# Memory attention of a two-layer decoder: prompt heads and decoded sequences in one interleaved order

### What does this kernel compute?

```python
def mem_attend(xn, k, v, w_q, q_g, w_o):
    n, t, _ = xn.shape
    q = rmsnorm((xn @ w_q).reshape(n, t, H_MEM, HEAD_DIM), q_g) * HEAD_DIM ** -0.5
    s = jnp.einsum('nthd,nmhd->nhtm', q, k.astype(q.dtype)).astype(jnp.float32)
    p = jax.nn.softmax(s, axis=-1)
    o = jnp.einsum('nhtm,nmhd->nthd', p, v).reshape(n, t, -1)
    return o.astype(w_o.dtype) @ w_o
...
        xp = xp + mem_attend(rmsnorm(xp, norm_mem_g[layer]), mk, mv, mem_w_q[layer], mem_q_norm_g[layer],
                             mem_w_o[layer]).astype(xp.dtype)
        xs = xs + mem_attend(rmsnorm(xs, norm_mem_g[layer]), cache_mem_k[layer], cache_mem_v[layer],
                             mem_w_q[layer], mem_q_norm_g[layer], mem_w_o[layer]).astype(xs.dtype)
```

### What does the change do?

The scores of each prompt head get one of two PSUM banks and stay there: the copy of the scores to SBUF is gone, and the maxima and the exponentials read PSUM. Queries are read in place. The value tile is turned by PE transposes of the tile in place, where it was copied and multiplied by the identity. The loops over heads are written out. One fixed order per engine (`rest`) mixes heads and decoded sequences: the decoded scores stand behind the second head's scores and ahead of the first head's turned probabilities, and the decoded outputs stand in two halves between the later heads. A hook `between` in the side functions runs `early` before the last query head is normalised: the first head's scores, its value rows and maxima, and the zeroing of `m_qb`. The cached keys and values are fetched as before.

The bodies of the removed functions stand in the kernel above. The same three `between` lines are added to `side_pe` ahead of `sums(i)` and to `side_dve` ahead of `normed(i)`.

```diff
-        def side_act(act, w, layer, tile0, n0, cols, late):
+        def side_act(act, w, layer, tile0, n0, cols, late, between=None):
...
             for i in range(HM):
                 if late + i >= w.n:
+                    if between:
+                        between()
                     rates(i)
...
-        def att_act(act, st, tq, tv, rows_out):
...
-        def att_pe(pe, st, tk, rows_out):
...
-        def att_dve(dve, chain, st, bias, cat):
...
-        def after_att(eng, st):
...
-        def mdec_act(act, layer):
...
-        def mdec_pe(pe, layer):
...
+        (b_p0, b_p1, b_pt, b_v0, b_v1) = carve([2 * NM, 2 * NM, 2 * NM, NM, NM])
+        b_p, b_v = (b_p0, b_p1), (b_v0, b_v1)
+        b_nm, b_l = ([PMEM[:, 4 * k + 2 * i:4 * k + 2 * i + 2] for i in range(2)] for k in range(2))
+        b_mx, b_r = PMEM[:, 8:10], PMEM[:, 10:12]
+        class MemoryAct:
+            def __init__(self, act, st, layer):
+                self.act, self.st, self.layer = act, st, layer
+            def value_rows(self, i):
+                self.act.wait_ge(sem("att_vt"), self.st.at(i))
+                self.act.activation(b_v[i % 2], PS[:, 0, 0:NM], ACT.Copy).then_inc(sem("att_vr"), 1)
+            def exponentials(self, i):
+                self.act.wait_ge(sem("att_nm"), self.st.at(i))
+                for q in range(2):
+                    c = slice(q * NM, (q + 1) * NM)
+                    ins = self.act.activation(b_p[i % 2][:, c], PS[:, 4 + i % 2, c], ACT.Exp, bias=b_nm[i % 2][:, q:q + 1], accum_out=b_l[i % 2][:, q:q + 1])
+                ins.then_inc(sem("att_exp"), 1)
+            def turned(self, i):
+                self.act.wait_ge(sem("att_turned"), self.st.at(i))
+                self.act.activation(b_pt, PS[:, 6, 0:512], ACT.Copy).then_inc(sem("att_pt"), 1)
+            def decoded(self):
+                self.act.wait_ge(sem("mdec_nm"), self.layer + 1)
+                self.act.activation(m_p, PS[:, 1, 0:NM], ACT.Exp, bias=u_nm, accum_out=u_l).then_inc(sem("mdec_exp"), 1)
+            def rest(self):
+                self.exponentials(0)
+                self.value_rows(1)
+                self.exponentials(1)
+                self.decoded()
+                self.turned(0)
+                for i in (2, 3):
+                    self.exponentials(i)
+                    self.turned(i - 1)
+                    self.value_rows(i)
+                self.turned(3)
+        class MemoryPe:
+            def __init__(self, pe, st, layer, tiles):
+                self.pe, self.st, self.layer, self.tiles = pe, st, layer, tiles
+            def scores(self, i):
+                pe = self.pe
+                after_side(pe, self.layer, HM + i + 1)
+                if i > 1:
+                    pe.wait_ge(sem("att_exp"), self.st.at(i - 2))
+                for q in range(2):
+                    mm = pe.matmul(PS[:, 4 + i % 2, q * NM:(q + 1) * NM], BIG[:, MQ + i, q * P:(q + 1) * P], BIG[:, MK + i, 0:NM], start=True, stop=True)
+                mm.then_inc(sem("att_sc"), 1)
+            def value_rows(self, i):
+                pe = self.pe
+                if i:
+                    pe.wait_ge(sem("att_vr"), self.st.at(i - 1))
+                for k in range(2):
+                    mm = pe.transpose(PS[:, 0, k * P:(k + 1) * P], BIG[:, MV + i, k * P:(k + 1) * P], IDENT)
+                mm.then_inc(sem("att_vt"), 1)
+            def turned(self, i):
+                pe = self.pe
+                pe.wait_ge(sem("att_p"), self.st.at(i))
+                for k in range(2):
+                    for q in range(2):
+                        mm = pe.transpose(PS[:, 6, k * TP + q * P:k * TP + (q + 1) * P], b_p[i % 2][:, q * NM + k * P:q * NM + (k + 1) * P], IDENT)
+                mm.then_inc(sem("att_turned"), 1)
+            def outputs(self, i):
+                pe = self.pe
+                pe.wait_ge(sem("att_pt"), self.st.at(i))
+                pe.wait_ge(sem("att_vr"), self.st.at(i))
+                pe.wait_ge(sem("att_done"), i + (self.st.base + 1))
+                for k in range(2):
+                    mm = pe.matmul(PS[:, 7, 0:TP], b_v[i % 2][:, k * P:(k + 1) * P], b_pt[:, k * TP:(k + 1) * TP], start=(k == 0), stop=(k == 1))
+                mm.then_inc(sem("att_o"), 1)
+            def decoded_scores(self):
+                pe = self.pe
+                pe.wait_ge(sem("mdec_q"), self.layer + 1)
+                for b in range(NB):
+                    unit, full, arrived = mem_unit(self.layer, b)
+                    pe.wait_ge(full, arrived)
+                    for h in range(HM):
+                        at_ = b * HM * NS + h * NS
+                        mm = pe.matmul(PS[h * NS:(h + 1) * NS, 1, 0:NM], m_qb[:, at_:at_ + NS], unit[:, h * NM:(h + 1) * NM], start=(b == 0), stop=(b == NB - 1))
+                mm.then_inc(sem("mdec_sc"), 1)
+            def decoded_turned(self):
+                pe = self.pe
+                pe.wait_ge(sem("mdec_exp"), self.layer + 1)
                 for i in range(2):
+                    mm = pe.transpose(PS[:, 2, i * P:(i + 1) * P], m_p[:, i * P:(i + 1) * P], IDENT)
+                mm.then_inc(sem("mdec_turned"), 1)
+            def decoded_outputs(self, batches):
+                pe = self.pe
+                if batches[0] == 0:
+                    pe.wait_ge(sem("mdec_p"), self.layer + 1)
+                for b in batches:
+                    V = mem_unit(self.layer, b)[0][:, HM * NM:2 * HM * NM].rearrange("p (i h d) -> p i h d", i=2, h=HM)
+                    for i in range(2):
+                        for h in range(HM):
+                            at_ = b * 2 * HM * NS + (i * HM + h) * NS
+                            mm = pe.matmul(PS[h * NS:(h + 1) * NS, 3, 0:P], m_pz[:, at_:at_ + NS], V[:, i, h, :], start=(b == 0 and i == 0),
+                                           stop=(b == NB - 1 and i == 1))
+                    if b < SLOTS:
+                        mm.then_inc(ring_used, 1)
+                if batches[-1] == NB - 1:
+                    mm.then_inc(sem("mdec_o"), 1)
+            def decoded_back(self):
+                self.pe.wait_ge(sem("mdec_os"), self.layer + 1)
+                self.pe.transpose(PS[:, 1, 0:P], m_o, IDENT).then_inc(sem("mdec_back"), 1)
+            def early(self):
+                self.scores(0)
+                after_tiles(self.pe, self.tiles)
+                self.value_rows(0)
+            def rest(self):
+                self.scores(1)
+                self.value_rows(1)
+                self.decoded_scores()
+                self.turned(0)
+                self.outputs(0)
+                self.scores(2)
+                self.decoded_turned()
+                self.turned(1)
+                self.value_rows(2)
+                self.outputs(1)
+                self.scores(3)
+                self.decoded_outputs(range(0, 4))
+                self.turned(2)
+                self.value_rows(3)
+                self.outputs(2)
+                self.decoded_outputs(range(4, NB))
+                self.turned(3)
+                self.outputs(3)
+                self.decoded_back()
+        class MemoryDve:
+            def __init__(self, dve, chain, st, layer):
+                self.dve, self.chain, self.st, self.layer = dve, chain, st, layer
+            def maxima(self, i):
+                self.dve.wait_ge(sem("att_sc"), self.st.at(i))
+                self.chain(self.dve.tensor_reduce(b_mx, PS[:, 4 + i % 2, 0:512].rearrange("p (q k) -> p q k", q=2), AXX, ALU.max))
+                self.dve.tensor_scalar(b_nm[i % 2], b_mx, -1.0, None, ALU.mult).then_inc(sem("att_nm"), 1)
+            def probabilities(self, i):
+                self.dve.wait_ge(sem("att_exp"), self.st.at(i))
+                self.chain(self.dve.reciprocal(b_r, b_l[i % 2]))
+                for q in range(2):
+                    c = slice(q * NM, (q + 1) * NM)
+                    ins = self.dve.tensor_scalar(b_p[i % 2][:, c], b_p[i % 2][:, c], b_r[:, q:q + 1], None, ALU.mult)
+                ins.then_inc(sem("att_p"), 1)
+            def output(self, i):
+                self.dve.wait_ge(sem("att_o"), self.st.at(i))
+                self.dve.tensor_copy(HT[:, i, 0:TP], PS[:, 7, 0:TP]).then_inc(sem("att_done"), 1)
+            def decoded_queries(self):
+                self.dve.tensor_copy(own(m_qb, MQS), BIG[:, MQ:MQ + HM, TP:T].rearrange("p h (b t) -> p b h t", t=TS)).then_inc(sem("mdec_q"), 1)
+            def decoded_maxima(self):
+                self.dve.wait_ge(sem("mdec_sc"), self.layer + 1)
+                self.chain(self.dve.tensor_reduce(u_mx, PS[:, 1, 0:NM], AXX, ALU.max))
+                self.dve.tensor_scalar(u_nm, u_mx, -1.0, None, ALU.mult).then_inc(sem("mdec_nm"), 1)
+            def decoded_rows(self):
+                self.dve.wait_ge(sem("mdec_turned"), self.layer + 1)
+                self.dve.tensor_copy(own(m_pz, MPS), PS[:, 2, 0:2 * P].rearrange("p (k b t) -> p b k t", b=NB, t=TS)).then_inc(sem("mdec_p"), 1)
+            def early(self):
```

(92 more changed lines are left out.)

### Where does the old version spend its time?

How to read it: one execution, slowest core, us unless ns; L and a number is a source line. 1 busy time by engine, 2 the same in 40 slices (tenths; PEclk the granted TensorE clock), 3 DMA queues, 4 the chain that set the end, 5 groups by cost and what they waited for, 6 DMA issues and landing times.

```text
span 3212.9 us, 60407 instructions
## 1 busy us (share of the span) xinstructions
PE 3038.7 (95%) x23302; PEld 2916.1 (91%) x23302; DVE 1776.8 (55%) x2718; ACT 1407.5 (44%) x1897; POOL 57.3 (2%) x106
## 2 busy tenths in 40 slices
PE   7999997799799999999999998899789999999997
PEld 7999995598699999999999997699689999999997
DVE  5455555456565656566566675555465455454553
ACT  4344672347543333333344386455653333333332
POOL 0000000000000000000001000000000000000000
PEclk9999999899899999999999998999989999999999
DMA  6444429844445546555454445654354444444442
GB/s 234 149 157 146 152 96 378 317 155 174 157 172 189 191 169 201 179 178 201 160 202 163 158 146 188 233 188 163 138 173 168 170 157 170 157 168 163 165 165 100
DMA packets 100179, 569.47 MB, mean 177 GB/s; under 512 B 12194, under 2 KB 13346, under 8 KB 46034
## 3 DMA queue, kind: packets, MB, share of 16 engines
q1 hardware_dynamic: 87698, 520.02, 45.4%
q0 software_dynamic: 8896, 38.70, 3.6%
q10 hardware_dynamic: 3456, 8.91, 0.8%
HBM read 551.82 MB, written 15.76 MB: 177 GB/s over the span
## 4 chain that ended last, share of the span: by engine, by line
PE 90%; DMA 4%; DVE 2%; ACT 2%; issue 1%; SPq 1%; DVEq 0%; POOL 0%; ACTq 0%; POOLq 0%
PE ps L634 28%; PE ps L636 27%; PE ps L642 27%; DMA spare<-in_dil_v 3%; PE ps L1063 0%; DVE x_lo L593 0%; PE ps L1557 0%; SPq L2304 0%; DMA ring<-in_slc 0%; PE ps L2103 0%; DMA spare<-in_slc 0%; PE ps L1423 0%; DMA x<-in_ret_tab 0%; ACT x_hi L587 0%; DMA pages<-in_pages 0%
## 5 line engine op out<-in xcount | busy, mean ns | idle before, releaser
L606 ACT ACTIVATE w_hi<-ring 128x1024 fp32r<-128x1024 f32 (+1 forms) x842 | 856.5, 1037 | 850.6 <-PE ps L642 844.7
L614 DVE TENSOR_TENSOR w_lo<-ring,w_hi 128x1024 fp32r<-128x1024 f32 (+1 forms) x842 | 975.1, 1199 | 52.1 <-ACT w_hi L606 52.0
L634 PE MATMUL ps<-x_hi,w_hi 128*128 128x288 f32 (+1 forms) x4560 | 728.9, 302 | 58.8 <-DVE x_lo L593 30.5
L634 PEld LDWEIGHTS ps<-x_hi,w_hi 128*128 128x128 f32 x4560 | 650.7, 192 | 78.6 <-issue 70.5
L636 PE MATMUL ps<-x_lo,w_hi 128*128 128x288 f32 (+1 forms) x4560 | 709.4, 298 | 0.0
L642 PE MATMUL ps<-x_hi,w_lo 128*128 128x288 f32 (+1 forms) x4560 | 704.0, 296 | 2.0 <-DVE w_lo L614 2.0
L636 PEld LDWEIGHTS ps<-x_lo,w_hi 128*128 128x128 f32 x4560 | 647.4, 192 | 0.0
L642 PEld LDWEIGHTS ps<-x_hi,w_lo 128*128 128x128 f32 x4560 | 642.0, 190 | 2.4 <-DVE w_lo L614 2.4
L634 PE MATMUL ps<-hid_hi,w_hi 128*128 128x288 f32 x2048 | 314.9, 296 | 0.0
L636 PE MATMUL ps<-hid_lo,w_hi 128*128 128x288 f32 x2048 | 314.9, 296 | 0.0
L642 PE MATMUL ps<-hid_hi,w_lo 128*128 128x288 f32 x2048 | 314.9, 296 | 0.0
(11 more groups left out here) (429 smaller groups left out, 1930.2 us busy)
## 6 DMA issues: line engine op xcount, KB each, us to landing
ring<-in_mlp SPq DMA_DIRECT2D x256, 1024.0 KB, 4.8
ring<-in_ev_w_in SPq DMA_DIRECT2D x56, 1024.0 KB, 4.9
ring<-in_od_w_in SPq DMA_DIRECT2D x37, 1024.0 KB, 4.8
ring<-in_w_out SPq DMA_DIRECT2D x32, 1024.0 KB, 4.8
ring<-in_dil_k SPq DMA_DIRECT2D x32, 640.0 KB, 9.2
spare<-in_dil_v SPq DMA_DIRECT2D x32, 640.0 KB, 11.4
ring<-in_mem_w_kv SPq DMA_DIRECT2D x16, 1024.0 KB, 4.8
cmp_pages<-in_cmp POOLq DMA_DIRECT2D x64, 256.0 KB, 2.9
```

What stands on the lines that cost most here:

```text
L606: act.activation(WH[:, (w.chunk + c) % CHUNKS, 0:cw], slot(w.seg, j)[:, half * CH:half * CH + cw], ACT.Copy).then_inc(w_hi, 1)
L614: dve.tensor_tensor(WL[:, (w.chunk + c) % CHUNKS, 0:cw], slot(w.seg, j)[:, half * CH:half * CH + cw], WH[:, (w.chunk + c) % CHUNKS, 0:cw]. ...
L634: pe.matmul(bank, WH[:, buf, k * P:(k + 1) * P], hi[:, half * kc + k, 0:cols], start=(half == 0 and k == 0), stop=False)
```

### How long did it take before?

| what | value |
|---|---|
| time, median of 3 runs | 3232.13 us |
| time of the profiled execution | 3214.46 us (span 3212.9 us) |
| PE busy over the span | 95% |
| DVE, ACT busy over the span | 55%, 44% |
| layer 0: end of the last head's norm | 815.18 us |
| layer 0: end of the copy that completes the attention | 849.94 us |
| layer 1: first score matmul, last transpose back | 2304.24 us, 2337.74 us |
| TensorE's granted clock, 827 to 834 us and 834 to 854 us | 1.00 and 0.85 of full speed |

### What was predicted before the run?

TensorE bounds the kernel, but hand-overs between PE, ACT and DVE set the memory attention's time. Per layer 5.6 us of wait plus PE's chain gave 26.0 against 34.8; 3232.1 - 17.5 = 3214.6 us, range 3207 to 3222.

### What happened to the run time?

The edit saved 1.0% of the run time.

The kernel after took 3201.54 us, the median of 4 runs (3181.53 to 3201.88), against 3231.64 us before; the ratio is 0.9897, with a 95% interval of 0.9856 to 0.9939. The prediction was 3214.6 us with a range of 3207 to 3222.

What follows compares the result with a forecast made beforehand.

Steps and rivals of the forecast that it cites:

- The memory attention: From the last query head's norm to the completing copy: 26.0 us against 34.8, 8.8 us less a layer, 17.5 in both.
- the dropped score and query copies: In the memory attention: dropping them was named with the other edits behind 8.8 us less a layer; no size of its own.
- The wait for the cached keys: Decoded scores wait for sequences 4 to 7, about 5.2 us behind the norm, plus some 0.4 us of matmuls.
- The early start of head 0: Ahead of the last query norm: nearly all it wins is spent waiting for the keys of sequences 4 to 7.
- The clock: Rival: PE's blocked queue exposes waits, runs longer at half clock; layer 36 us or more, kernel 3236 us; slower 0.02.
- PE's chain behind the decoded scores: Turns, copies and outputs 10.1 us, scores 2.1, decoded outputs 5.5, waits 1.8, final division, transpose and copy 0.9.
- a half of the decoded outputs: In PE's chain: 64 matmuls of 128x128 in 2.97 us, the other half a little less; about 5.5 us together.
- the output projection and the MLP behind move up unchanged: Behind the memory attention: these stages were expected to start earlier but otherwise stay the same, with no term in the sum.
- The base and the range: Whole kernel: 17.5 us taken off 3232.1 us gives 3214.6 us, range 3207 to 3222.

### Why was the prediction right in its direction and wrong in its size?

The measured gain of about 25 us has two causes of about the same size. The memory attention, with the decoded sequences between the prompt heads, is 12.3 us shorter in the traces. And with the loop over the prompt heads written out, stalls of TensorE on its own instructions in the MLP are gone; the loop written out alone, in the kernel before, gave a ratio of 0.996, some 11 to 13 us, with an interval of 0.9932 to 0.9989, which is 4 to 22 us. I had named only the first.

- **The memory attention: right in kind, too large.** I had forecast 8.8 us less in each layer by putting the decoded sequences into the gaps between the prompt heads. From the last query head's norm to the copy that completes the attention the traces show 34.8 us before and 28.4 and 28.9 us after, 12.3 us less in both layers together. That the interleaving is the cause is shown by the kernel that kept all else and put the decoded sequences behind the heads: these stretches took 35.6 and 35.0 us, as long as before. I had also named the dropped score and query copies among the gains; without the interleaving they gave none. But the heads of that kernel ran at a granted clock of 0.50 for 18 of their 25 us in layer 0, so what the dropped copies and the new order of a head do at full clock isn't shown.
- **The wait for the cached keys: right in kind, mis-sized.** I had said that the decoded scores would end 5.6 us behind the last query norm, as the DMA ended 5.2 us behind it in the kernel before, at 820.3 us. They ended 7.2 us behind it. I had taken the end of the dense traffic for the arrival. In the kernel before some packets were still moving after 820.3 (the stretch, its length, the busy time of PE, PEld, DVE, ACT and POOL, the granted clock, the DMA share and GB/s):

```profile
820.50:821.00 0.50, 0.39 (x1) 0.40 (x2) 0.00 (x0) 0.50 (x3) 0.00 (x0) 0.50 0.06 25
821.00:822.00 1.00, 1.00 (x3) 0.78 (x3) 0.44 (x3) 1.00 (x5) 0.00 (x0) 0.50 0.03 12
```

The last of these transfers was issued at 811.9 us and landed 10.1 us later, at 822.0, which is 6.8 us behind the norm and not 5.2. In the kernel after it was issued at 809.3 and landed 9.9 us later, at 819.2, 6.5 us behind the norm, and the matmul that waits for it starts at 819.22; its group takes 0.64 us. The Trainium skill, "DMA: Bandwidth & Descriptors", section "Anatomy of one DMA — SWDGE (gpsimd) path", states for a transfer issued by GpSimd that the semaphore moves only once the last byte is confirmed in the target memory; the order in the trace agrees for these, which SyncE issues, as the DMA share is 0.02 from 818.5 to 819 us and 0.00 in the microsecond in which the matmul starts.
- **The early start of head 0: I had called it spent in the wait; it costs.** With head 0 begun after the norm instead of ahead of it the decoded scores ended 7.4 us behind the norm, nearly as with the early start (7.2), but layer 0's memory attention took 25.6 us instead of 28.4. The early start takes PE's work out of the wait and leaves it idle there.
- **The clock: the step of my sum that failed inside the stage.** I had summed PE's chain behind the decoded scores as 20.4 us, and named half clock only as the way to a slower kernel. At full clock that stretch takes 18.2 us (three kernels: without the early start, with almost no transfer for sequences 4 to 7, and in layer 1 with the wait filled by matmuls that nothing uses); in the kernel after it takes 21.2 us, as the granted clock falls to 0.50 there for part of it. My 20.4 mixed the two clocks without saying so: a half of the decoded outputs I had taken at 2.97 us from a row of before that ran at a granted clock of 0.53 for most of its length (846 to 848 us), and at full clock it took 1.95 us in the kernel after. So 20.4 lay near 21.2 by luck. With 5.6 us ahead of it the sum was 26.0 us, against 28.4 measured: 1.6 us of the difference lie in the wait and 0.8 in the chain. The Trainium skill, "TensorE: Matmul & The Clock Gate", in the part on the HAM clock gate, states that the gate has two ratios only, half and full, and that it is set by how busy PE has been; the trace agrees, as head 0's output took 2.08 us at a granted clock of 0.50 and head 3's 1.13 at 1.00, and the first fall came after PE had been busy for 0.64 to 0.78 us in each 2.
- **The step that failed in the total: that the output projection and the MLP behind move up unchanged.** The sum put nothing for a change there. In the kernel before PE stands 3.5 to 5.2 us on its own instructions where the MLP loop of layer 1 jumps back to its next quarter, and the granted clock falls to half behind it. One trace of before has one such place (span 3221.8 us) and another has two (3224.8 us), the third none (3212.9 us), and instructions are loaded anew only in the executions that have one (21 and 29 packets of instructions from 2400 to 3180 us, against 11); eight traces of the other kernels, among them three of after, have none. One such place costs 5 to 7 us. With the loop over the four prompt heads written out in the kernel before, and nothing else changed, the time fell from 3227.53 to 3216.42 us (ratio 0.996, 0.9932 to 0.9989), with the memory attention as long as it was. The change writes out the same loop. All kernels without it share the gain, even the one whose memory attention is as long as before (ratio 0.9966). The size is less sure than the sign: the three traces of before lose 6 us to stalls on average, not 11; without a few very fast executions the two medians lie 8.5 us apart; and the unchanged kernel before, timed twice in one series, gave medians 8 us apart (3215.53 and 3223.73 us).
- **The base and the range.** I had taken the sum off 3232.1 us, a median of executions with stalls, while my rows came from an execution of 3214.46 us with none. That difference of 18 us stood in the table and should have been asked about. It is larger than my range was wide on either side. The base itself was high: two later series of 29 executions had medians of 3226.3 and 3227.5 us. The gain of the memory attention alone, 12.3 us, would have given 3220 us; the prediction of 3214.6 us was nearer to the 3201.5 us only because it overstated that gain.

What stays open: which addresses or pages of code make the jump miss, and why only in some executions; the stalls were seen in traces of before alone, and their frequency over all executions is inferred from the times. Most kernels also have a few executions 20 us or more faster than their median (3180 us and once 3166.6 for after, 3196 for before); none was caught in a trace. And without the early start some 3 us more are gained between the two layers' memory attentions, for no reason that was found.

### What carries over to other kernels?

Compare the profiled execution with the timed median before summing anything: if they differ by more than the gain in question, look first for what the profile lacks, such as an engine idle with "issue" at a jump of an outer loop. A loop that is written out or moved can change the time of a stage that it doesn't touch. And work that an early start pulls out of a wait is worth nothing if the wait ends by a transfer; on TensorE it can cost, since the idle time is paid again at half clock (here 3 us in each layer).

### What did the runs show of the hardware?

- PE stood 3.54, 3.71 and 5.21 us without a semaphore to wait for at a backward jump of an outer loop, each time with instruction packets of about 16 KB in the trace that other executions lack (0.48 MB in 29 packets, against 0.18 in 11). The Trainium skill, "Runtime: NRT & Kernel Launch", section "Instruction fetch mechanics", states that a taken branch to a target outside the current window of two pages forces a fetch before execution goes on. The traces agree that a fetch goes with the stop. They differ on the window: in an execution without a stall the first pass through the loop's body brought 6 packets of 16 KB, and the jumps back over all of it brought none. The same jump misses in some executions of one program and not in others.
- A matmul of fp32 operands with 256 columns shows as two instructions; six of them took 2.86 us at full clock, 0.48 us each.
- The same stretch of PE's chain took 18.2 us at full clock and 21.2 us where the granted clock was 0.50 for part of it.
